# Retention loop: outputs in two banks in turn, keys turned two steps ahead, state copied behind the outputs, normed rows turned behind the second tile

## The edit

The outputs of step r go to bank 5 or 3 by the parity of r. The turned normed rows take a bank from the rotation, behind the second tile of the step. Queries and keys are turned for r + 2 behind the scores of r + 1, and two of them ahead of the loop. The copy of the state is a step of its own, behind that and ahead of the exponentials of the memory attention.

```diff
--- before.py
+++ after.py
@@ -149,7 +149,7 @@
             tile(i)
             if i == 0:
                 e.ret_out(r)
-                e.ret_turn(r - 1)
+                e.ret_state(r)
             if i == 2:
                 e.ret_norm(r)
             if i == 4:
@@ -199,6 +199,7 @@
 
     head_tiles(e, before, first, 16)
     e.ret_keys(16 * k)
+    e.ret_keys(16 * k + 1)
     out_proj(e, before, lambda j: e.feature(0, k, j))
     gates = iter(range(4, 20))
 
@@ -212,8 +213,6 @@
         r = 16 * k + s
         if s == 0:
             e.ret_scores(r)
-        if s < 15:
-            e.ret_keys(r + 1)
         if 4 <= s < 12:
             e.mem_scores(0, k, s - 4)
         if after is not None and 8 <= s < 12:
@@ -233,9 +232,11 @@
             gate()
         if s < 15:
             e.ret_out(r)
-            if s:
-                e.ret_turn(r - 1)
             e.ret_scores(r + 1)
+        if s < 14:
+            e.ret_keys(r + 2)
+        if s < 15:
+            e.ret_state(r)
         if 4 <= s < 12:
             e.mem_exp(0, k, s - 4)
             if s % 2:
@@ -253,6 +254,8 @@
             gate()
         if s < 15:
             e.ret_norm(r)
+        if s:
+            e.ret_turn(r - 1)
         if 4 < s < 13 and s % 2 == 0:
             e.mem_turn(0, k, (s - 6) // 2)
         if after is not None and 10 <= s < 14:
@@ -376,7 +379,7 @@
     glu_store = glu_load = conv = ln_sum = ln_split = ln_join = ln_stats = ln_std = ln_block = nothing
     mem_scores = mem_exp = mem_scale = mem_turn = mem_values = nothing
     out_half = out_scale = residual_load = residual = nothing
-    ret_keys = ret_scores = ret_out = ret_norm = ret_turn = nothing
+    ret_keys = ret_scores = ret_out = ret_state = ret_norm = ret_turn = nothing
 
 
 class Blocks(Steps):
@@ -549,6 +552,9 @@
         def bank16(i):
             return psum16[:, i, :]
 
+        def out_bank(r):
+            return 5 if r % 2 else 3
+
         def cell(i, n):
             return small[:, i:i + n]
 
@@ -988,15 +994,16 @@
                         t.wait_ge(*empty(("v", k, hp, c)))
                         if not first:
                             t.wait_ge(s_stbf, N.at("stbf", r - 1 if c else r - 13))
-                        fill(("o", r), 5)
+                        b = out_bank(r)
+                        fill(("o", r), b)
                         for h in range(2):
-                            o = bank(5)[:, h * DV:(h + 1) * DV]
+                            o = bank(b)[:, h * DV:(h + 1) * DV]
                             ins = t.matmul(o, lhsT=ST[r % 2][:, h, :], rhs=v[:, c, h * DV:(h + 1) * DV],
                                            start=True, stop=first)
                             if not first:
                                 ins = t.matmul(o, lhsT=q[:, h, :], rhs=state_bf[:, 2 * hp + h, :],
                                                start=False, stop=True)
-                        ins.then_inc(s_full[5], 1)
+                        ins.then_inc(s_full[b], 1)
                         fill(("d", r), 6)
                         for h in range(2):
                             ins = t.matmul(bank(6)[:, h * DV:(h + 1) * DV],
@@ -1006,8 +1013,9 @@
 
                     def ret_turn(self, r):
                         t.wait_ge(*empty(("o", r)))
-                        fill(("tn", r), 3)
-                        turned(3, ON[r % 2], 3).then_inc(s_full[3], 1)
+                        b = tile_bank()
+                        fill(("tn", r), b)
+                        turned(b, ON[r % 2], 3).then_inc(s_full[b], 1)
 
                     def out_half(self, L, k, nb, h):
                         w = ("out", L, k, nb, h)
@@ -1227,7 +1235,7 @@
                     def ret_out(self, r):
                         k, hp, c = r // 16, r % 16 // 4, r % 4
                         first = k % ngs == 0 and c == 0
-                        o2 = bank(5)[:, 0:2 * DV].rearrange("p (h v) -> p h v", h=2)
+                        o2 = bank(out_bank(r))[:, 0:2 * DV].rearrange("p (h v) -> p h v", h=2)
                         d2 = bank(6)[:, 0:2 * DV].rearrange("p (h v) -> p h v", h=2)
                         v.wait_ge(*full(("o", r)))
                         for h in range(2):
@@ -1258,8 +1266,9 @@
                         v.wait_ge(*full(("tn", r)))
                         v.wait_ge(*empty(("fm", 0, k, 6 + 3 * hp)))
                         y3 = yT[:, 3 * hp:3 * hp + 3, h_cols(c)]
-                        v.tensor_tensor(out=y3, in0=bank16(3)[:, 0:384].rearrange("p (m t) -> p m t", m=3), in1=y3,
-                                        op=ALU.mult).then_inc(s_free[3], 1)
+                        b = N.full(("tn", r))[0]
+                        v.tensor_tensor(out=y3, in0=bank16(b)[:, 0:384].rearrange("p (m t) -> p m t", m=3), in1=y3,
+                                        op=ALU.mult).then_inc(s_free[b], 1)
 
                     def out_scale(self, L, k, nb):
                         if (L, k, nb) == (0, 0, 0):
@@ -1446,20 +1455,23 @@
                                      bias=lnb[:, cb:cb + 1]).then_inc(s_act, 1)
                         N.up("act", (k, cb))
 
-                    def ret_norm(self, r):
+                    def ret_state(self, r):
                         hp = r % 16 // 4
                         a.wait_ge(*empty(("d", r)))
                         a.wait_ge(*full(("o", r)))
                         a.activation(out=state_bf[:, 2 * hp:2 * hp + 2, :], in_=state[:, 2 * hp:2 * hp + 2, :], func=AF.Copy
                                      ).then_inc(s_stbf, 1)
                         N.up("stbf", r)
+
+                    def ret_norm(self, r):
+                        b = out_bank(r)
                         a.wait_ge(s_rs, N.at("rs", r))
                         if r >= 2:
                             a.wait_ge(*full(("tn", r - 2)))
                         for h in range(2):
-                            ins = a.activation(out=ON[r % 2][:, h * DV:(h + 1) * DV], in_=bank(5)[:, h * DV:(h + 1) * DV],
+                            ins = a.activation(out=ON[r % 2][:, h * DV:(h + 1) * DV], in_=bank(b)[:, h * DV:(h + 1) * DV],
                                                func=AF.Identity, scale=r_rs[r % 2][:, h:h + 1], bias=r_nb[r % 2][:, h:h + 1])
-                        ins.then_inc(s_free[5], 1)
+                        ins.then_inc(s_free[b], 1)
 
                     def mem_exp(self, L, k, i):
                         c, p = i // 2, i % 2
```

## What the kernel has to compute

```python
def step(state, qkv):                      # one chunk of 128 rows, 8 heads of 128 (q, k) and 192 (v)
    qn, kn, vn = qkv
    scores = jnp.einsum('bihd,bjhd->bhij', qn, kn) * intra[None]
    inner = jnp.einsum('bhij,bjhv->bihv', scores, vn)
    cross = jnp.einsum('bihd,bhdv->bihv', qn, state) * xi[None, :, :, None]
    new_state = state * chunk_decay[None, :, None, None] + jnp.einsum(
        'bjhd,bjhv->bhdv', kn * zeta[None, :, :, None], vn)
    return new_state, inner + cross
...
o = ((o - mu) * lax.rsqrt(var + EPS)).reshape(b, s, BRANCH_WIDTH)   # per head and row
...
scores = jnp.einsum('bshd,bmhd->bhsm', q, mem_k) * (XATTN_HEAD_DIM ** -0.5)   # memory attention
p = jax.nn.softmax(scores, axis=-1)
o = jnp.einsum('bhsm,bmhd->bshd', p, mem_v)
...
y = jnp.concatenate([branch, xa], axis=-1) * jax.nn.silu(gate)
x = x + rmsnorm(y @ w_out, norm_post_g[i])
```

## Baseline

| | before |
|---|---|
| time, median of 3 runs | 2691.87 us (2689.7 to 2694.36) |
| the profiled execution: time; span of its slowest core | 2674.19 us; 2672.7 us |
| granted TensorE clock, mean of the span, by core | 0.964 to 0.970 |
| TensorE matmul busy | 2291.1 us (86%) |
| VectorE, ScalarE, GpSimd busy | 1189.9 (45%), 1288.2 (48%), 473.7 us (18%) |
| TensorE idle before the outputs (L994), until the normed rows (L1460) | 44.1 us, 49 times |
| TensorE idle before the scores (L979), until the copy of queries and keys (L1495) | 44.5 us, 47 times |
| TensorE idle before the convolution (L913), until its loads | 89.5 us, 35 times |
| stretch 1609 to 1725 us, one retention loop: TensorE busy; granted clock | 104.13 of 116 us; 1.00 |

### Its profile

How to read it: one execution, slowest core, us unless ns; L and a number is a source line. 1 busy time by engine, 2 the same in 40 slices (tenths; PEclk the granted TensorE clock), 3 DMA queues, 4 the chain that set the end, 5 groups by cost and what they waited for, 6 DMA issues and landing times.

```text
span 2672.7 us, 49280 instructions; the slowest of 8 cores (2638.7 to 2672.7 us)
## 1 busy us (share of the span) xinstructions
PE 2291.1 (86%) x14896; PEld 1112.0 (42%) x14896; DVE 1189.9 (45%) x2970; ACT 1288.2 (48%) x2663; POOL 473.7 (18%) x845
## 2 busy tenths in 40 slices
PE   3678876759989898989989898998989899998985
PEld 1244342324444345444444345444454345443432
DVE  4256261315454347345363247345373356434324
ACT  2366371434464536355373536445373545555442
POOL 2244241101220014001230014100230013100000
PEclk9899998889999999999999999999999999999998
DMA  7995899993449644694538744594537844595862
GB/s 213 273 285 207 251 191 209 219 231 138 155 141 269 191 156 161 204 259 130 189 119 249 218 158 155 192 256 143 197 130 224 236 148 176 167 265 148 254 188 102
DMA packets 205085, 520.90 MB, mean 195 GB/s; under 512 B 23712, under 2 KB 122272, under 8 KB 178976
## 3 DMA queue, kind: packets, MB, share of 16 engines
q1 hardware_dynamic: 186144, 504.24, 60.5%
q0 software_dynamic: 16960, 12.69, 4.2%
q10 hardware_dynamic: 1728, 0.83, 0.1%
HBM read 458.87 MB, written 84.08 MB: 203 GB/s over the span
## 4 chain that ended last, share of the span: by engine, by line
PE 49%; DMA 18%; ACT 9%; issue 8%; DVE 7%; SPq 4%; POOL 3%; ACTq 1%; DVEq 0%; POOLq 0%
PE psum L810 28%; PE psum L1028 15%; DMA glu_s<-stage 6%; DMA CW<-cw_s 6%; PE psum L913 3%; DMA convT<-ret_w_in 2%; SPq L1805 2%; ACT ON L1460 1%; POOL small L1602 1%; DMA convT<-conv_w_in 1%; DMA convT<-ret_w_out 1%; PE psum L816 1%; ACT yT L1384 1%; ACT qkT L1495 1%; DVE G L1125 1%
## 5 line engine op out<-in xcount | busy, mean ns | idle before, releaser
L810 PE MATMUL psum<-hT,WS 128*128 128x512 bf16 x4128 | 964.7, 383 | 42.0 <-POOL WS L703 15.5
L810 PEld LDWEIGHTS psum<-hT,WS 128*128 128x128 bf16 x4128 | 386.7, 98 | 535.4 <-issue 132.2
L1028 PE MATMUL psum<-WS,yT 128*128 128x512 bf16 x2048 | 454.3, 382 | 12.3 <-DMA WS<-wo_s 5.5
L810 PE MATMUL psum<-WS,hT 128*128 128x384 bf16 (+1 forms) x2080 | 428.0, 358 | 24.9 <-ACT V L1361 8.3
L1028 PEld LDWEIGHTS psum<-WS,yT 128*128 128x128 bf16 x2048 | 201.2, 99 | 257.7 <-issue 22.6
L1534 POOL TENSOR_TENSOR small<-small,mhalf 128x1 f32<-128x1 f32 x132 | 77.4, 587 | 1253.4 <-DVE small L1277 721.9
L1269 DVE TENSOR_TENSOR convT<-psum,gpost 128x512 f32<-128x512 f32 x128 | 88.5, 692 | 468.7 <-ACT junk L1300 468.1
L810 PEld LDWEIGHTS psum<-WS,hT 128*128 128x128 bf16 x2080 | 198.3, 99 | 210.7 <-issue 50.2
L913 PE MATMUL psum<-G,CW 128*32 128x512 bf16 x3072 | 206.2, 415 | 89.5 <-DMA CW<-cw_s 89.5
L1557 POOL TENSOR_TENSOR QK<-G 128x512 bf16<-128x512 f32 x128 | 162.7, 1271 | 519.9 <-DVE G L1125 518.7
L1384 ACT ACTIVATE yT<-psum 128x512 bf16<-128x512 f32 x256 | 152.4, 595 | 177.5 <-PE psum L810 177.3
(11 more groups left out here) (103 smaller groups left out, 2682.3 us busy)
## 6 DMA issues: line engine op xcount, KB each, us to landing
WS<-wo_s SPq DMA_DIRECT2D x60, 1024.0 KB, 6.3
WS<-wfm_s SPq DMA_DIRECT2D x53, 1024.0 KB, 7.6
G<-glu_s SPq DMA_DIRECT2D x384, 135.0 KB, 6.1
WS<-wug_s SPq DMA_DIRECT2D x46, 1024.0 KB, 7.4
X<-x SPq DMA_DIRECT2D x64, 512.0 KB, 8.9
X<-xm_s SPq DMA_DIRECT2D x64, 512.0 KB, 6.5
WS<-wqk_s SPq DMA_DIRECT2D x28, 1024.0 KB, 5.3
CW<-cw_s SPq DMA_DIRECT2D x96, 256.0 KB, 8.1
```

The costliest lines, as they stand in the source:

```text
L810: ins = t.matmul(out, lhsT=l, rhs=r, start=(i == 0), stop=(i == len(pairs) - 1))
L1028: ins = t.matmul(bank(b), lhsT=yT[:, OUT_ROWS[8 * h + i], h_cols(c)], rhs=w_tile(w)[:, i, :], start=(h == 0 and i == 0), stop=(h == 1 and ...
```

## A guess before measuring

TensorE was taken to set the pace in the retention loop. Stops of 16.8 us against 9.0 us saved gave +8 us a loop, +64 over eight, taken as +60 for overlap with first loads: 2752 us, range 2708 to 2785.

## Measured

Run time went up by 4.0%.

| | before | after |
|---|---|---|
| time, median | 2690.78 us (4 runs, 2685.39 to 2694.36) | 2793.36 us (3 runs, 2793.14 to 2807.57) |
| ratio | | 1.040, 95% interval 1.0356 to 1.0445 |
| profiled execution: time, span of its slowest core | 2674.19, 2672.7 us | 2793.14, 2791.6 us |
| TensorE busy | 2291.1 us | 2319.7 us |
| TensorE idle for the exponentials at the turn of the normed rows | none | 146.8 us, 63 times |

By the ratio the kernel became about 108 us slower (0.04 x 2690.78).

What follows compares the result with a forecast made beforehand.

Steps and rivals of the forecast that it cites:

- both old waits of TensorE go: Retention loop: waits of 5.4 us for copies of turned queries and keys and 3.6 us for normed rows vanish, 9.0 us.
- the fifth draw from the four banks: Eight steps with memory attention: the turn draws fifth, gets the memory scores' bank, free about 4.2 us after the outputs.
- The length of the stop: At the turn, TensorE ready at about 2.1 us, bank free at 4.2: about 2.1 us a step, 16.8 a loop.
- TensorE goes on at its old speed after each stop: Steps with memory attention: only the stop itself is counted, 2.1 us each; no size is given for slower tiles.
- nothing else holds TensorE once the two old waits are gone: Retention loop: only the stop at the turn, 16.8 us, is set against the 9.0 us saved; no other wait is counted.
- The two terms of the forecast: Each of eight retention loops: 16.8 us of stops at the turn against 9.0 us of waits saved, +8 us.
- A gain of 9.0 us a loop: Retention loop: the removed waits for copies and normed rows are counted as 9.0 us saved.
- the other way out that the forecast named: At the turn: early exponentials free the bank in time, 72 us less, 2620 us; chance of over 0.2% faster 0.08.

## Looking back

### Why the prediction was right in direction and too small

The main cause of the measured +4.0% is the order on ScalarE: the copy of the state, which must wait for VectorE, now stands ahead of the memory attention's exponentials, and these hold a bank of the rotation of four that TensorE needs next. TensorE waited 146.8 us for them, in 63 of the 64 steps that have them. With only that order put back the kernel took 1.0075 times the time before in place of 1.040; with only that order changed in the kernel before it took 2785.5 us against 2684.7 (one execution). The new draw of the turn of the normed rows from the same rotation is the second cause: with the turned rows in a bank of their own, and the outputs therefore in one, the kernel gained some 28 us with late exponentials and 21 us with early ones, by differences of the ratios. What is left of the change with both put back is worth nothing measurable (0.9997).

Step by step ("a loop" is the sixth of the eight retention loops, about 101 us long in the changed kernel, unless it says otherwise):

- That both old waits of TensorE go, for the normed rows before the outputs and for the copied keys before the scores (9.0 us in the loop read): right. Of 44.1 us before the outputs and 44.5 before the scores no line is left; one wait of 2.5 us for the copied state stands before the outputs.
- That the turn of the normed rows is the fifth draw from the four banks and gets the bank of the memory scores, in eight steps a loop: right, 63 waits, each ended by the exponentials. One part of it was told too narrowly. With the turned rows in their own bank and the outputs in one, the late exponentials stopped TensorE nearly as long, 17.9 against 19.0 us a loop, at the next fill that met the bank. The late release is the cause; the turn was only the first fill to meet it.
- The length of the stop, forecast as 2.1 us in every step, 16.8 a loop: nearly right for the usual step, short for the first. It was 3.67 us in the first step, 2.24 in six and 1.88 in the last, 19.0 in all. Once a loop ScalarE loads a table for the exponentials, 1.28 us. In the kernel before the same load (at 1634.89 us) was followed by no wait of TensorE for the exponentials; behind the state copy it lies on the path. That is 2.2 of the missing 5.6 us a loop (13.6 measured in the loop read, 8 forecast).
- That TensorE goes on at its old speed after each stop: this step failed, the forecast had no term for it. The tile behind the longest stops ran at a granted clock of 0.53 to 0.57, the 1.2 GHz level, and took 3.50 and 3.20 us instead of 1.89: 2.9 us in this loop, 3.6 on the average of the last six. The busy time of TensorE rose by 28.6 us for the same 14896 matmuls.
- That nothing else holds TensorE once the two old waits are gone: this failed too. New small waits stand in the loop, 0.6 us for the copy of V and 1.8 for the gates' bank against 0.2, and one of 1.75 us right behind each loop but the first, for a bank that VectorE frees. Over the whole span the waits for the gates' banks went from 10.4 to 20.4 us and those for VectorE (L1144) from 2.2 to 14.5. With the turned rows in their own bank they were 8.3 and 2.3, so they go with the turn's draw from the rotation. The items of the loop (stop 19.0, small waits 2.4, slow tiles 2.9, less 9.9 of old waits) add to 14.4 us, where 13.6 was measured, so they overlap by some 0.8.
- Over the whole profiled executions the span grew by 118.9 us. The two terms of the forecast, 8 x 16.8 = 134 us of stops less 8 x 9.0 = 72 us of old waits, make +62; measured were 146.8 and 88.6, +58. Each was short, by 12 and 17 us, and that they cancel is luck. What put the time outside the range is what had no term: 28.6 us of longer busy time and 32.1 us of other waits.
- By the ratio the kernel lost about 108 us. The forecast of 2752 us was 60 us of that, and its upper end, 2785, lay below the 2793 measured.

A gain of 9.0 us a loop was booked as though a wait that is removed were time that is won. With the state order put back alone that gain should have shown as some 70 us, and it did not: 10.8 us of waits stood in the loop against 9.9. So the other way out that the forecast named, early exponentials and 2620 us, was too good as well; its condition was nearly met there, and the kernel took 20 us more than before. In the changed kernel the steps without memory attention did win 3.4 us (21.5 to 19.6, 22.8 to 21.4). In those with it the same four banks were asked for once more a step, and TensorE waited for other readers of them.

The Trainium skill, "Perfetto Trace Analysis", section "Optimization Strategy", reads the same gap repeating on the engine that should be saturated as a sign that there may not be enough SBUF or PSUM for the next tile. The trace agrees, with 2.24 us at the turn in step after step; but the runs show that here the better cure is an earlier release of the bank: with the exponentials ahead of the state copy the kernel is 20 us above the time before, with a bank of its own for the turn (and one for the outputs) instead 80.

### What to carry to other kernels

Before an operation is moved ahead on an in-order engine, look for what stands behind it that releases a shared buffer, and take the release time from the moved operation's own wait: an operation that must wait for another engine holds everything queued behind it. When a buffer joins a rotation, write the draws of one step in a row and find for each the reader that must be done four draws later. And size a new stop with what else becomes exposed by it, here a table load once a loop and a slow tile after it, rather than with the usual step alone.

### What the runs showed of the hardware

A stop of TensorE of a few microseconds has a second price, and it is not set by the length of the stop alone. On the profiled core the tiles behind the longest stops, 3.64 to 3.67 us, took 2.77 to 3.62 us in all of the last six loops; but on core 2 of the same execution the same stop was followed by a tile of 1.89 us in two of the six (at 737.95 and 2338.82 us). And a shorter stop can be enough: in the fourth of the eight loops a step in which it had waited 2.25 us was followed by a tile of 3.28 us (at 1087.77 us), while behind most waits of 2.24 us the tile took 1.89. Of 26 waits of 2.2 to 2.54 us with no second wait behind them five were followed by a slow tile; of six with 0.6 us more before the tile, five. What tells the two kinds of 2.24 us waits from one another stays open.
